# Neighbourhood attention: 160 keys a tile on column-ordered tokens, and a value product of one head's columns

### What does this kernel compute?

```python
GRID_W, NA_HEADS, NA_HEAD_DIM, WIN_COLS, CONV_KERNEL = 64, 16, 64, 16, 31
# neighbourhood_attention_group: rows = 4, kr = 4
col_start = np.clip(c - WIN_COLS // 2, 0, GRID_W - WIN_COLS)
col_mask = (c[None, :] >= col_start[:, None]) & (c[None, :] < col_start[:, None] + WIN_COLS)
s = jnp.einsum("brwhd,brkvhd->bhrwkv", qg, k_rows) * (NA_HEAD_DIM ** -0.5)
s = jnp.where(col_mask[:, None, :], s + bias, NEG_INF)
p = jax.nn.softmax(s.reshape(B, NA_HEADS, rows, GRID_W, kr * GRID_W), axis=-1)
o = jnp.einsum("bhrwkv,brkvhd->brwhd", p.reshape(s.shape), v_rows)

# first_block
a, gate, q, k, v = jnp.split(rms_norm(x, pre_mix_g[l]) @ w_in[l], splits, axis=-1)
yc = conformer_conv_group(a, gate, ...)   # GLU, 31-tap depthwise conv, LayerNorm, swish
ya = neighbourhood_attention_group(q, k, v, rpb[l])
x = x + rms_norm(jnp.concatenate([yc, ya], axis=-1) @ w_out[l], post_mix_g[l])
```

### Which lines change?

The tokens are ordered by grid column from the input projections to the attention's output, so that a tile of 128 queries needs 160 neighbouring keys; a second view of the input, `x_columns`, is loaded for it. The order is turned back where the convolution's input and the attention's output are copied out of PSUM. Scores, bias, maximum and exponential work on 2 x 160 columns. The probabilities lie in a buffer with zeroed edges, so that the four transposes of 128 columns stay; the value product takes all 128 keys of the own tile and 32 of the other, for the 64 columns of one head. In ScalarE's list of sides, the one of the mixer's product comes ahead of the LayerNorm's.

```diff
+        KEY0, KEYS = (0, 96), 160
+        def in_rows(v):
+            return v.rearrange("p k (r c) -> p k r c", r=4)
+        def in_columns(v):
+            return v.rearrange("p k (c r) -> p k r c", r=4)
-        na_p = [ar(14576 + 512 * i, 512) for i in range(4)]
+        na_w = [ar(14576 + 512 * i, 512) for i in range(4)]
+        na_p = [w[:, 96:416] for w in na_w]
...
 # TensorE, attention
-                        ins = e.matmul(b[:, :], QT1[:, pr, it * P:(it + 1) * P], na_km[pr % 2], start=True, stop=pr >= 4)
+                        km = na_km[pr % 2].rearrange("p (h n) -> p h n", h=2)[:, :, KEY0[it]:KEY0[it] + KEYS]
+                        ins = e.matmul(b[:, 0:2 * KEYS], QT1[:, pr, it * P:(it + 1) * P], km, start=True, stop=pr >= 4)
                         if pr < 4:
-                            ins = e.matmul(b[:, :], ident, na_p[i % 4], start=False, stop=True)
+                            ins = e.matmul(b[:, 0:2 * KEYS], ident, na_p[i % 4], start=False, stop=True)
...
-                        for c in range(4):
-                            ins = e.transpose(b[:, c * P:(c + 1) * P], na_p[i % 4][:, c * P:(c + 1) * P], ident)
+                        for h in range(2):
+                            for m, a in enumerate((96 + KEYS * h + 32 * it, (224, 0)[it] + KEYS * h)):
+                                ins = e.transpose(b[:, (2 * h + m) * P:(2 * h + m + 1) * P], na_w[i % 4][:, a:a + P], ident)
...
+                        tb, z = na_tb[i % 2], slice(96 * it, 96 * it + 32)
                         for h in range(2):
-                            for jt in range(2):
-                                ins = e.matmul(b[:, h * P:(h + 1) * P],
-                                               na_tb[i % 2][:, h * 256 + jt * P:h * 256 + (jt + 1) * P],
-                                               V1[:, jt, pr * P:(pr + 1) * P], start=jt == 0, stop=jt == 1)
+                            o, c = b[:, h * 64:(h + 1) * 64], slice(pr * P + 64 * h, pr * P + 64 * h + 64)
+                            e.matmul(o, tb[:, 2 * h * P:(2 * h + 1) * P], V1[:, it, c], start=True, stop=False)
+                            ins = e.matmul(o, tb[z, (2 * h + 1) * P:(2 * h + 2) * P], V1[z, 1 - it, c], start=False, stop=True)
...
 # ScalarE: the convolution's input; the attention's output in the same way, with VectorE's low part
-                        e.activation(UT[:, ct:ct + 2, 15:271], two(b), ACT.Copy).then_inc(u_c, 1)
+                        e.activation(in_rows(UT[:, ct:ct + 2, 15:271]), in_columns(two(b)), ACT.Copy).then_inc(u_c, 1)
...
-ya_side(), ln_side(),
-                                       mix_side(), norm_side(
+ya_side(), mix_side(), ln_side(),
+                                       norm_side(
...
 # VectorE
+                for w in na_w:
+                    e.memset(w[:, 0:96], 0.0)
+                    ins = e.memset(w[:, 416:512], 0.0)
+                ins.then_inc(na_pad, 1)
-                        src = sps[0][:, :]
+                        src = sps[0][:, 0:2 * KEYS]
...
 # loads of x for the norm, and the arrays made ahead of the launch
-                    e.dma_start(X0[:, :, c * 512:(c + 1) * 512], xd[:, :, c * 512:(c + 1) * 512]).then_inc(d_xt[c], 16)
+                    e.dma_start(X0[:, :, c * 512:(c + 1) * 512], xp[:, :, c * 512:(c + 1) * 512]).then_inc(d_xt[c], 16)
...
-    A["xt"] = g["x"][0].T.reshape(16, 128, 256).transpose(1, 0, 2)
+    A["x_columns"] = g["x"][0].reshape(4, 64, 2048).transpose(1, 0, 2).reshape(256, 2048)
+    A["xt"] = A["x_columns"].T.reshape(16, 128, 256).transpose(1, 0, 2)
...
-    A["bias"] = b.reshape(8, 2, 2, 128, 256).transpose(0, 2, 3, 1, 4).reshape(8, 2, 128, 512)
+    b = b.transpose(0, 2, 1, 4, 3).reshape(8, 2, 2, 128, 256)
+    A["bias"] = np.stack([b[:, :, 0, :, 0:160], b[:, :, 1, :, 96:256]], axis=1).transpose(0, 1, 3, 2, 4).reshape(8, 2, 128, 320)
```

More of the change, by code:

```diff
@@ L289, in two_blocks @@
         xd = d["x"].rearrange("(t p) n -> p t n", p=P)
+        xp = d["x_columns"].rearrange("(t p) n -> p t n", p=P)
         od = out.rearrange("(t p) n -> p t n", p=P)
@@ L345, in two_blocks @@
             "lat_q", "qr_e", "uk_c", "kr_c")
-        rs_in, r_half, dve_own, x_l, u_d, cv, upad, na_m, na_r = sems(
-            "rs_in", "r_half", "dve_own", "x_l", "u_d", "cv", "upad", "na_m", "na_r")
+        rs_in, r_half, dve_own, x_l, u_d, cv, upad, na_pad, na_m, na_r = sems(
+            "rs_in", "r_half", "dve_own", "x_l", "u_d", "cv", "upad", "na_pad", "na_m", "na_r")
         ya_l, ln_b, ln_n, ln_y, yc_l, mx_b, mx_a, x_a, up_s, up_l = sems(
@@ L604, in na_side @@
                         b = bank(1, (na_tc, i + 1))
+                        q.wait_ge(na_pad, 1)
                         q.wait_ge(na_e, i + 1)
-                        for c in range(4):
-                            ins = e.transpose(b[:, c * P:(c + 1) * P], na_p[i % 4][:, c * P:(c + 1) * P], ident)
+                        for h in range(2):
+                            for m, a in enumerate((96 + KEYS * h + 32 * it, (224, 0)[it] + KEYS * h)):
+                                ins = e.transpose(b[:, (2 * h + m) * P:(2 * h + m + 1) * P], na_w[i % 4][:, a:a + P], ident)
                         ins.then_inc(na_t, 1)
@@ L950, in na_side @@
                     if part == "e":
-                        s3 = (sps[0] if pr < 4 else na_p[k])[:, 0:512].rearrange("p (h n) -> p h n", h=2)
+                        s3 = (sps[0][:, 0:2 * KEYS] if pr < 4 else na_p[k]).rearrange("p (h n) -> p h n", h=2)
                         p3 = na_p[k].rearrange("p (h n) -> p h n", h=2)
@@ L969, in na_side @@
                             ins = e.activation(SG[2 + n][:, it, c0 + 64 * h:c0 + 64 * h + 64],
-                                               sps[1][:, h * P + 64 * h:h * P + 64 * h + 64], ACT.Copy,
+                                               sps[1][:, 64 * h:64 * h + 64], ACT.Copy,
                                                scale=na_rc[k][:, h:h + 1])
@@ L979, in ya_side @@
                         q.wait_ge(ya_t, 2 * n + pair + 1)
-                        turn_hi(tb_hi, 8 + 4 * n + 2 * pair, b).then_inc(ya_h, 1)
+                        kt = 8 + 4 * n + 2 * pair
+                        e.activation(in_rows(tb_hi[:, kt:kt + 2, :]), in_columns(two(b)), ACT.Copy).then_inc(ya_h, 1)
             def ln_side():
@@ L1379, in act @@
             e.dma_start(VC[:, :], d["vec"]).then_inc(d_vec, 16)
-            sides = [Side(g) for g in (x_side(), glu_side(), u_side(), qk_side(), v_side(), na_side(), ya_side(), ln_side(),
-                                       mix_side(), norm_side(B1, X1, (2, 3), (mx_a, 2), (mx_q, 4), mix_ss, "pre_mlp_g", x1_ss),
+            sides = [Side(g) for g in (x_side(), glu_side(), u_side(), qk_side(), v_side(), na_side(), ya_side(), mix_side(), ln_side(),
+                                       norm_side(B1, X1, (2, 3), (mx_a, 2), (mx_q, 4), mix_ss, "pre_mlp_g", x1_ss),
                                        up_side(), down_side(),
@@ L1498, in ya_side @@
                         q.wait_ge(ya_h, k + 1)
-                        turn_lo(tb_hi, tb_lo, 8 + 2 * k, TBK["ya", k]).then_inc(ya_l, 1)
+                        kt = 8 + 2 * k
+                        e.tensor_tensor(in_rows(tb_lo[:, kt:kt + 2, :]), in_columns(two(TBK["ya", k])),
+                                        in_rows(tb_hi[:, kt:kt + 2, :].bitcast(F32)), ALU.subtract).then_inc(ya_l, 1)
             def ln_side():
```

### Where does the old version spend its time?

One profiled execution on the slowest core, in us unless ns is written; L12 is line 12 of the kernel. 1 busy time (PEld: TensorE's weight loads), 2 busy tenths in 40 slices (PEclk: granted clock), 3 DMA queues, 4 the chain that ended last, 5 costly groups with the idle time before them and its releaser, 6 DMA issues.

```text
span 2201.1 us, 27404 instructions
## 1 busy us (share of the span) xinstructions
PE 2175.0 (99%) x9986; PEld 1790.6 (81%) x9986; DVE 1350.2 (61%) x1791; ACT 1080.0 (49%) x1500; POOL 56.2 (3%) x70
## 2 busy tenths in 40 slices
PE   8999999999999999999999999999999999999999
PEld 6887777788888888888878888888888888788887
DVE  5898767655555555555677545556445666666764
ACT  6544565644443444444465444444444555555442
POOL 0000100000000000000000000000000010000000
PEclk9999999999999999999999999999999999999999
DMA  9654446566666665666566665555666564555875
GB/s 324 184 186 161 146 149 211 181 183 192 209 185 197 184 191 190 188 194 184 174 200 192 193 193 171 172 171 175 208 201 200 173 193 143 163 182 168 327 240 163
DMA packets 117493, 420.42 MB, mean 191 GB/s; under 512 B 13168, under 2 KB 13168, under 8 KB 117104
## 3 DMA queue, kind: packets, MB, share of 16 engines
q1 hardware_dynamic: 115216, 411.04, 58.8%
q0 software_dynamic: 2000, 7.34, 1.1%
q10 hardware_dynamic: 144, 0.28, 0.0%
HBM read 408.12 MB, written 10.49 MB: 190 GB/s over the span
## 4 chain that ended last, share of the span: by engine, by line
PE 80%; DVE 2%; issue 0%; ACT 0%; POOL 0%; ACTq 0%; DVEq 0%
PE g L560 25%; PE g L562 25%; PE g L561 25%; PE s L539 2%; PE s L779 0%; PE s L778 0%; DVE wlo L1409 0%; DVE ta_lo L1579 0%; PE s L786 0%; PE s L711 0%; PE s L710 0%; DVE arena L1572 0%; PE s L653 0%; ACT whi L878 0%; PE s L720 0%
## 5 line engine op out<-in xcount | busy, mean ns | idle before, releaser
L1409 DVE TENSOR_TENSOR wlo<-raw,whi 128x1024 fp32r<-128x1024 f32 x734 | 893.7, 1222 | 609.3 <-ACT whi L878 607.7
L878 ACT ACTIVATE whi<-raw 128x1024 fp32r<-128x1024 f32 x734 | 772.1, 1057 | 665.7 <-PE g L562 657.4
L560 PE MATMUL g<-whi,ta_hi 128*128 128x512 f32 x1920 | 766.6, 399 | 11.7 <-DVE wlo L1409 9.5
L562 PE MATMUL g<-whi,ta_lo 128*128 128x512 f32 x1920 | 750.0, 391 | 0.0
L561 PE MATMUL g<-wlo,ta_hi 128*128 128x512 f32 x1920 | 748.7, 390 | 0.0
L560 PEld LDWEIGHTS g<-whi,ta_hi 128*128 128x128 f32 x1920 | 361.5, 188 | 86.9 <-issue 15.8
L562 PEld LDWEIGHTS g<-whi,ta_lo 128*128 128x128 f32 x1920 | 361.0, 188 | 77.5
L561 PEld LDWEIGHTS g<-wlo,ta_hi 128*128 128x128 f32 x1920 | 361.9, 188 | 73.3 <-issue 2.2
L560 PE MATMUL g<-whi,tb_hi 128*128 128x512 f32 x1008 | 399.3, 396 | 0.8 <-ACT arena L1060 0.8
L562 PE MATMUL g<-whi,tb_lo 128*128 128x512 f32 x1008 | 393.2, 390 | 0.0
L561 PE MATMUL g<-wlo,tb_hi 128*128 128x512 f32 x1008 | 392.6, 389 | 0.0
(11 more groups left out here) (215 smaller groups left out, 931.7 us busy)
## 6 DMA issues: line engine op xcount, KB each, us to landing
raw<-in_w_in SPq DMA_DIRECT2D x320, 512.0 KB, 4.1
raw<-in_w_up SPq DMA_DIRECT2D x128, 512.0 KB, 3.5
raw<-in_w_down SPq DMA_DIRECT2D x128, 512.0 KB, 3.6
raw<-in_w_out SPq DMA_DIRECT2D x64, 512.0 KB, 4.1
raw<-in_w_a SPq DMA_DIRECT2D x32, 512.0 KB, 3.6
raw<-in_w_b SPq DMA_DIRECT2D x32, 512.0 KB, 4.8
raw<-in_w_ukv SPq DMA_DIRECT2D x16, 512.0 KB, 4.2
raw<-in_w_uq SPq DMA_DIRECT2D x12, 512.0 KB, 3.5
```

The source lines that it names most:

```text
L560: e.matmul(o, xh, wh, start=first, stop=False)
L562: ins = e.matmul(o, xl, wh, start=False, stop=last)
L878: e.activation(whi[u % RING][:, 0:n], raw[u % RAW][:, 0:n], ACT.Copy).then_inc(s_hi, 1)
L1409: e.tensor_tensor(l, r, h.bitcast(F32), ALU.subtract).then_inc(s_lo, 1)
```

### How fast was the old version?

| | |
|---|---|
| median of 3 runs | 2203.05 us (2201.14 to 2203.3) |
| the profiled execution: its time, its span | 2202.88 us, 2201.1 us |
| TensorE matmul busy | 2175.0 us (99%) |
| VectorE busy | 1350.2 us (61%) |
| ScalarE busy | 1080.0 us (49%) |
| chain that ended last | PE 80%, DVE 2% |
| score products (L598), records, mean | 32, 592 ns |
| value products (L615), records, mean | 128, 274 ns |
| attention's row maximum (L1485), mean in the later tiles | 686 ns |

### Faster or slower?

New time over old: 0.9986, so close to no change.

The median went from 2203.27 to 2198.74 us (20 executions each); the ratio of after to before is 0.9986, with a 95% interval of 0.9979 to 0.9992. That is 1.8 to 4.6 us less, and 7.7 us less was predicted. The medians differ by 4.5 us and the means (2202.87 and 2199.71 us) by 3.2 us, since the executions of both kernels lie in groups. The profiled execution after took 2198.54 us, its span is 2196.7 us.

What follows compares the result with a forecast made beforehand. TensorE, busy for 99% of the span, was taken as the bound; 7.7 us less from scores and bias, nothing from value products, 1 us given back and 1 us taken, summed to 2195.3 us, range 2190.5 to 2199.5.

Steps and rivals of the forecast that it cites:

- The scores: Attention's score and bias products on TensorE: 0.86 us scales to 0.54 with 320 columns; 24 products, together 7.7 us less.
- The weight load sets the pace, and I count nothing: Attention's value products on TensorE: halving their columns saves nothing, though up to 7 us if columns set the pace.
- The wait for the convolution: TensorE's 2.2 us wait for VectorE's last convolution operations: TensorE arrives near 6 us earlier, VectorE nearly as much; 1 us more.
- other side: Slower case: VectorE not earlier, wait about 6 us longer, lower clock longer, reads and memsets 2 us; about 2205 us, slower 0.05.
- The reordered ScalarE work: Around the convolution's end, where TensorE waits 0.8 us for ScalarE emptying a product bank: 1 us less.
- The clock: Matmuls after the convolution wait: longer at the lower clock, only in the slower case; no size of its own.

### Why was the prediction wrong?

Main cause: the gain of the narrower scores was spent in the value products: every change between products of 128 rows and of 32 rows costs TensorE about 0.14 us, 8.8 us in all, against 7.6 us gained in the scores. What the kernel did gain came from shorter waits and from fewer stretches at the lower clock.

| on the profiled spans, us | predicted | read |
|---|---|---|
| scores and bias, 24 products | -7.7 | -7.6 |
| value products, 16 tiles of 0.55 | 0 | +8.8 |
| waits of TensorE | -1 and +1 | -2.2 |
| stretches at 1.2 GHz | not counted | -3.4 |
| sum | -7.7 | -4.4 (span: -4.4) |

- **The scores** were right. The pace of a product of 512 columns, 0.86 us for its two records, scaled to 320 columns gives 0.54 us, and the trace after shows 0.54. With its bias product a tile saves 0.63 us, without it 0.32: 7.6 us for eight tiles of each kind.
- **"The weight load sets the pace, and I count nothing" for the value products** is the step that failed: the term put at nothing measured 8.8 us. Its first half holds as far as that the moving columns don't set the pace: with 64 columns and all rows, two records took 0.22 us, as with 128 columns. No run changed the width of the weights, so that the load is what sets it is argued and not shown. What I missed is that the new second product uses 32 of the 128 rows. Each tile then changes the row count four times, and each change costs about 0.14 us (0.55 / 4). The eight records that I took the pace from, near 1171 us in the profile before (0.98 us for eight records of 8 columns), are all of products of 8 rows: with no change of the row count among them they could not show what a change costs. Where the row count changes, the weights' load no longer starts ahead of its product. Three kernels show the cost. With all 128 rows put back in that product the kernel took 2190.1 us, 8.7 less. With the 32-row products of a tile put side by side, so that two changes are left, the value part took half of the excess less, 0.27 us a tile. With only the row cut made in the kernel before, at full width, the kernel took 2212.3 us, 9.1 more. The Trainium skill ("TensorEngine Tiling (Array Packing)", section "Key Properties") says that changing the tiling mode drains the array. These runs agree in that a change costs time, 0.14 us at 64 columns and 0.19 (0.77 / 4) at 128; that the array drains, or that a product of 32 rows is another mode, no trace here shows. The Trainium skill also gives ("TensorE: Matmul & The Clock Gate", section "LDWEIGHTS") a load time that depends on the columns of the weights and not on their rows, 107 ns for 128 columns as an estimate by its formula; the pace of 0.11 us a record agrees, though the records of the loads themselves last 0.19 us and overlap, and saving rows saved nothing.
- **The wait for the convolution** was forecast to grow by 1 us, because TensorE would come near 6 us earlier and VectorE nearly as much. It fell from 2.2 to 1.6 us. TensorE came 2.0 us earlier (its last value part in front of the wait starts at 264.4 instead of 266.4 us) and not near 6, since the value products took most of what the scores saved, and VectorE's row maximum over 320 elements took 486 ns instead of 686. The "other side" that I named, a wait 6 us longer, had its premise gone with that. The kernel with all 128 rows in the second value product supplies the premise: TensorE came 7.2 us earlier there, and the wait was 2.0 us. So VectorE, with its shorter operations, does come along, and the 1 us was not needed.
- **The reordered ScalarE work**: the wait for the emptied bank fell from 0.8 to 0.2 us. With the old order put back it was 1.1 us, and the executions at full clock took 0.3 to 0.5 us more; the prediction took 1 us from it.
- **The clock** was used only for the case on the slower side, and was the largest term that helped, after the scores. The sum put it at nothing. The profile before shows two stretches of 3.4 us at 1.2 GHz, a granted clock of 0.51 and 0.50, some 1.7 us each, both where TensorE came out of a wait of over 2 us. None of the 31 executions of the kernel before whose mean clock is on record reached 1.000; 12 of 20 after had. Those took 2198.0 to 2199.4 us; the four at 0.998 took 2202.1 to 2203.4, hardly less than before (2202.7 to 2203.9 at 0.998). So on equal terms of the clock the new kernel is shorter by no more than about 1 us, which is also what the profiles give without the stretches (-7.6 + 8.8 - 2.2 = -1.0). With the convolution's last operations emitted earlier in the kernel before, and the attention untouched, the time fell by 3.5 us (2199.7).

The measured median lies inside the range, but that is luck, by way of two errors of opposite sign: +8.8 us not counted in the value products, and about 5.6 us of waits and clock not counted on the other side.

What stays open is which wait brings a low stretch. The wait of 2.5 us near 1875 us is in the kernel before and after, and only in the former was it followed by one. With the 32-row products side by side a stretch came at 380 us instead, and none of its nine executions was free of one by its mean clock, though its early waits are as short as after the change. With the row cut alone in the kernel before, a stretch followed a wait of 1.6 us, and after the change a wait of 1.6 us in the same place was followed by none. So the length of the wait alone doesn't decide, and that the change itself made the stretches rarer is argued from 12 of 20 against none of 31, with no run that isolates it.

### What carries over to other kernels?

Count a small product by its pace between starts, and keep the row count of neighbouring products the same: a product of 32 rows saved nothing by itself and cost some 0.14 to 0.19 us at every change of the row count. If fewer rows hold the data, taking the full row count was 8.7 us faster here (filling such rows with zeros was not tried), and products of equal row count side by side cost half the changes. Before a small gain is put down to the work that was removed, look at the granted clock of both profiles: two stretches of 3.4 us, half of each lost, explain 3.4 us here, and one of the two lies in code that the change doesn't touch.

### What was unexpected of the hardware?

- Cutting a product's rows from 128 to 32, with all else equal, made its part of a tile longer: 1.56 us instead of 0.89.
- The cost lies in the changes and not in the 32-row product: eight records took 1.34 us to the next product with four changes and 1.12 with two.
- A product right behind a 32-row product pays as well: 0.64 us for 320 columns, where it took 0.59 behind a product of 128 rows and 64 columns and 0.54 is the undisturbed pace.
- The executions of one unchanged kernel lie in groups: after the change 12 at 2198.0 to 2199.4 us with a mean clock of 1.000, four at 2199.3 to 2200.7 with 0.999 and four at 2202.1 to 2203.4 with 0.998.
